# Hybrid decoder block on 8 cores: rotation angles moved into FFN1, one weight split and one half of the SSM inputs moved later

## The chip, the cores and the metric

One Trainium2 chip, all 8 NeuronCores, one launch. Every core computes the whole first feed-forward layer for all 1024 tokens (it needs the tokens ahead of its own for the recurrence) and then the rest of the block for its own 128 tokens; the cores exchange nothing. The metric is the device time of the slowest core in microseconds (us). The engines are named as in the profile: PE is TensorE's matmuls, PEld its weight loads, DVE VectorE, ACT ScalarE, POOL GpSimd, SP SyncE, which issues the weight transfers.

## The reference

The block is a pair of SwiGLU feed-forward layers around a token mixer, each with a pre-norm modulated by a conditioning vector. The mixer joins a gated short convolution and an S5 state-space layer (SSM) with a complex diagonal:

```python
h = modulate(rms_norm(x, g_ffn1), sh1, sc1)
x = x + 0.5 * gt1 * swiglu(h, w1_a, w3_a, w2_a)          # FFN1
h = modulate(rms_norm(x, g_mix), sh2, sc2)
gate_b, gate_c, v, u, glog_a, glog_b = split(h @ w_in)
y_a = (gate_b * short_conv(gate_c * v, conv_w)) @ w_conv_out
s = s5_ssm(u, ...) + d_skip * u                           # x_t = a x_{t-1} + b u_t; y = Re(c x)
s = gelu(s); s = s * sigmoid(s @ w_glu)
merged = sigmoid(glog_a) * y_a + sigmoid(glog_b) * (s @ w_ssm_out)
x = x + gt2 * (merged @ w_out)
h = modulate(rms_norm(x, g_ffn2), sh3, sc3)
x = x + 0.5 * gt3 * swiglu(h, w1_b, w3_b, w2_b)          # FFN2
return rms_norm(x, g_final)
```

The tokens are 1024, the width 1024, the feed-forward width 2816 (22 tiles of 128), the SSM width 512 with 32 groups of 64 complex states. A power of the diagonal over t tokens is a radius exp(t Re) and a rotation by the angle t Im, for which the kernel needs sine and cosine of angles reduced to one turn.

## The kernel before

The program is one list of weight **units** of 128x1024 numbers (512 KB), in the order in which PE uses them. FFN1's are `("up", 0, f)` and `("up", 1, f)` for the two halves of tile f, then, after every fourth tile, four `("down", c, q)` units of the way back, each with two output tiles m. The last tiles' two leftovers are the `("last", 5, k)` units, four output tiles each, at half the depth. Then come four `("history", 0, k)` units (the SSM input u of the older tokens), and the units of the mixer for the core's own tokens: `own_u`, `b`, `gate_a`, `gate_b`, `c` and `v`, `glu`, `ssm_out`, `conv_out`, `w_out`; then FFN2.

Matmuls in FFN1 and history are made of three products of a high and a low part. ACT copies the **high part** (`high(u)`), POOL in FFN1 and DVE from the history units on subtract it for the **low part** (`low(u)`). A history unit's `low` on DVE also adds to `u_bias_part` (two operations, L1309 and L1312) ahead of its two `w_low` operations (L1318), because there the norm's scale and shift are folded into weights and a bias. `SPLIT_WHILE[i]` lists the units that are split while unit i is worked on; for unit `("last", 5, 1)` it is history unit 1.

Each engine runs its own list, written out in the kernel as a loop over the units; semaphores join the lists. What matters here:

- **DVE in FFN1**: for `up` units of f = 2 to 15, two modulation columns (`ada_pair`), then `gated` (L1350: fg_plain, and after ACT's `fg_high` the low part, L1352); for `down` units `residual` (L1358), which adds an output tile to x. PE has two PSUM buffers for output tiles, so tile n + 2 waits for residual n.
- **The last down group** (c = 4): DVE also computes the rotation angles of four quarters (`turn_angles`, seven operations on 128x512) ahead of residuals 0, 1, 2 and 4, and `turn_powers` ahead of residuals 2, 3, 4 and 6 (the tables ANGLES_AT and POWERS_AT). Between them ACT makes radius, sine and cosine of a quarter (`turn_table`, an Exp table and a Sin table), and PE transposes the powers (L710) for ACT's `decay_copy`.
- **The last units**: DVE computes `low` of history unit 0 ahead of residuals 0 to 3 and `low` of history unit 1 ahead of residuals 4 to 7; from residual 4 on each is followed by one low part of x (`x1_low_part`, L1429, called x_low in the trace), and the last four of these follow at the end. ACT squares x, POOL adds the squares (L548).
- **The SSM on the core's tokens**: PE computes the inputs in two halves (`inputs(0)`, `inputs(1)`, L770). Both write the same four PSUM banks, so `inputs(1)` waits until DVE has read the first half (`turn_back` of quarters 0 and 1). DVE then reads the second half (quarters 2 and 3), scans (`recurrence`), rotates (`turn_forth`) and tells PE `states_ready`. PE meanwhile runs units `gate_a`, `gate_b`, `c`, `v`; `c` waits until DVE has read both halves. Then PE makes the SSM's outputs (L782), transposes b (`turn_b`, L737) and the gated values (`turn_gv`, which waits for `gate_values` and `halo_values` of DVE). Behind `states_ready` DVE first makes three low parts of `conv_out` units, then these two.

Of the kernel before, what the change touches and what calls it, by code (L numbers as in the profile page):

```python
# [20 lines left out]
ACT = mybir.ActivationFunctionType  # L21
# [4 lines left out]
P = 128  # L26
# [135 lines left out]
def low_on_pool(u):  # L162

    return u < FIRST_HISTORY
# [17 lines left out]


TURN_STEPS = 6
ANGLES_AT = ((0,), (1,), (2,), (), (3,), (), (), ())
POWERS_AT = ((), (), (0,), (1,), (2,), (), (3,), ())
TURNS_AT = ((0,), (1, 2), (3,), ())
POWERS_TURNED_AT = ((), (0,), (1, 2), (3,))
# [54 lines left out]
def block_kernel(nc, a, out):  # L243
    with ExitStack() as ctx:
# [8 lines left out]
        def sb(name, shape, offset, dt=F32):  # L253
            return nc.alloc_sbuf_tensor_at(name, shape, dt, offset=offset)
# [27 lines left out]

        turn = sb("turn", [P, 2, KP, P], rH + 32 * KB)
        decay = sb("decay", [P, 2, KP, P], rH + 48 * KB)
        angle = sb("angle", [P, 2, 4, P], rH)
        angle_whole = sb("angle_whole", [P, 2, 4, P], rH + 4 * KB)
        half_sine = sb("half_sine", [P, 2, 4, P], rH + 8 * KB)
        radius = sb("radius", [P, 2, 4, P], rH + 12 * KB)
        power = sb("power", [P, 2, 2, 4, P], rH + 16 * KB)
# [266 lines left out]
        def _(pe):  # L556
# [280 lines left out]
            for i, (kind, n, k) in enumerate(UNITS):  # L837
# [25 lines left out]
                elif kind in ("b", "gate_a", "gate_b"):  # L863
# [10 lines left out]
                        partials(1)  # L874
                    if (kind, n, k) == ("gate_a", 0, 1):
                        inputs(0)
                    if (kind, n, k) == ("gate_a", 1, 1):
                        inputs(1)
                    if (kind, n, k) == ("gate_b", 1, 1):
                        turn_s_gate()  # L880
# [63 lines left out]
        def _(act):  # L944
# [58 lines left out]
            def cosine(to, turns, scratch, told):  # L1003

                own.then(act.activation(scratch, turns, ACT.Sin, scale=TURN / 2))
                own.then(act.activation(scratch, scratch, ACT.Square))
                act.activation(to, scratch, ACT.Identity, scale=-2.0, bias=ones[:, 0:1]).then_inc(told, 1)
# [29 lines left out]
            def turn_table(quarter):  # L1037

                ks = slice(4 * quarter, 4 * quarter + 4)
                e = quarter % 2  # L1040
                act.wait_ge(S["angle_ready"], quarter + 1)
                if quarter >= 2:
                    act.wait_ge(S["power_ready"], 2 * quarter - 2)
                tau = cols[:, COL_TAU:COL_TAU + P]
                for kk in range(4):
                    act.activation(radius[:, e, kk, :], tau, ACT.Exp, scale=q["lre"][:, 4 * quarter + kk:4 * quarter + kk + 1]).then_inc(
                        S["turn_ready"], 1)
                act.activation(turn[:, 1, ks, :], angle[:, e, :, :], ACT.Sin, scale=TURN).then_inc(S["turn_ready"], 1)
                cosine(turn[:, 0, ks, :], angle[:, e, :, :], half_sine[:, e, :, :], S["turn_ready"])

            def decay_copy(n):
                quarter, part = divmod(n, 2)
# [186 lines left out]
        def _(dve):  # L1239
# [199 lines left out]
            def turn_angles(quarter):  # L1439

                ks = slice(4 * quarter, 4 * quarter + 4)
                e = quarter % 2
                tau = cols[:, COL_TAU:COL_TAU + P].rearrange("p (o n) -> p o n", o=1).to_broadcast([P, 4, P])
                if quarter == 0:

                    dve.wait_ge(S["unit_used"], LAST_UP + 1)
                elif quarter >= 2:

                    dve.wait_ge(S["turn_ready"], TURN_STEPS * (quarter - 1))
                angles(angle[:, e, :, :], angle_whole[:, e, :, :], q["phi_high"][:, ks], q["phi_low"][:, ks], tau, P)  # L1450
                dve.sem_inc(S["angle_ready"], 1)

            def turn_powers(quarter):
# [280 lines left out]
            for i, (kind, n, k) in enumerate(UNITS[:FIRST_OWN]):  # L1734
                if n == 0 and i in ADA_USE:
                    ada_pair(i)
                for u in SPLIT_WHILE[i]:
                    if not low_on_pool(u) and u >= EARLY_UNITS:
                        low(u)
                if kind == "up" and n == 0 and k == SSM_CONSTANTS_AT:  # L1740
                    ssm_constants()
                if kind == "up" and n == 1:
                    gated(i, k)
                    if i in ADA_USE:
                        ada_pair(i)
                last_group = (kind, n) == ("down", FT // GROUP_F - 1)
                if kind in ("down", "last"):
                    for j, m in DOWN_TILES[n_down:n_down + (2 if kind == "down" else 4)]:
                        if last_group:
                            part = 2 * k + m % 2  # L1750
                            for quarter in POWERS_AT[part]:
                                turn_powers(quarter)
                            for quarter in ANGLES_AT[part]:
                                turn_angles(quarter)
                        residual(n_down, m)
                        n_down += 1
                        if kind == "last" and m >= X1_LAG:
                            x1_low_part(m - X1_LAG)
                if kind == "last" and k == 1:
                    for m in range(KD - X1_LAG, KD):  # L1760
                        x1_low_part(m)
                if kind == "history":
                    if k == 0:
                        own_norm()
                    if k == 3:
                        for j in range(HISTORY):
                            u_end(j)
# [140 lines left out]
```

## Time and profile before

| | before |
|---|---|
| median of 2 runs | 1079.21 us (1078.98 to 1079.44) |
| the profiled execution | 1079.46 us |
| its span on the slowest core (core 3) | 1077.7 us |
| spans of the 8 cores | 1073.6 to 1077.7 us |
| mean granted TensorE clock of core 3 | 0.984 |
| busy: PE, PEld, DVE, ACT, POOL | 1019.5, 797.8, 545.5, 325.7, 200.5 us |
| chain that ended last | PE 88%, DVE 6%, DMA 2%, others 1% or less each |
| HBM read | 147.76 MB, 138 GB/s over the span |

The span is the time from the first to the last instruction of the profiled core; the execution's time has 1.8 us around it. All starts are in us from the start of the span. "Busy" is the time in which an engine runs instructions; matmuls overlap, so a busy PE need not be at its peak, and PEclk says which share of the full clock was granted. The chain follows, from the last instruction backwards, what released each step.

### The profile page before, as it was taken

What the parts mean: (1) busy time and instruction counts of PE and PEld (TensorE: products, weight loads), DVE (VectorE), ACT (ScalarE), POOL (GpSimd) and SP (SyncE); (2) the same over time, 40 slices, a digit from 0 to 9 for tenths busy, and PEclk for the clock granted to TensorE, in tenths of its full rate; (3) what the DMA queues carried; (4) which work ended last, traced back from release to release, by engine and by line L of the source; (5) the groups of instructions that cost most, each with busy time, mean ns of one, the idle gap of its engine ahead of it and who ended that gap; (6) DMA issues with size and microseconds to landing.
All of it is one profiled execution on the core that took longest, in us unless ns stands there. A gap on an engine that the chain in (4) does not pass through costs nothing.

```text
span 1077.7 us, 11153 instructions; the slowest of 8 cores (1073.6 to 1077.7 us)
## 1 busy us (share of the span) xinstructions
PE 1019.5 (95%) x4552; PEld 797.8 (74%) x4552; DVE 545.5 (51%) x672; ACT 325.7 (30%) x420; POOL 200.5 (19%) x97
## 2 busy tenths in 40 slices
PE   1699999999999999999999999989899999989997
PEld 1487888888888888888888888868686444567886
DVE  4883453235522574235322000195861798687995
ACT  5323111112111241011211121175531102377784
POOL 0403121212121222122222212111510330000000
PEclk9899999999999999999999999999899999999999
DMA  9853433143422335124111111112026967687990
GB/s 273 279 176 112 162 117 98 41 174 118 157 66 82 126 116 177 58 78 142 55 59 40 51 47 59 40 40 90 8 78 186 321 208 273 221 304 228 341 309 20
DMA packets 41091, 149.01 MB, mean 138 GB/s; under 512 B 4560, under 2 KB 4688, under 8 KB 41040
## 3 DMA queue, kind: packets, MB, share of 16 engines
q1 hardware_dynamic: 40464, 146.82, 40.9%
q10 hardware_dynamic: 576, 1.48, 0.5%
q8 instruction: 36, 0.59, 0.2%
q14 instruction: 15, 0.12, 0.0%
HBM read 147.76 MB, written 0.52 MB: 138 GB/s over the span
## 4 chain that ended last, share of the span: by engine, by line
PE 88%; DVE 6%; DMA 2%; SPq 1%; POOL 1%; issue 1%; ACT 1%; DVEq 0%; ACTq 0%
PE psum L590 44%; PE psum L629 20%; PE psum L560 13%; PE psum L682 7%; DMA ada_raw<-in_ada 2%; POOL w_low L515 1%; PE psum L694 1%; PE psum L753 1%; DVE angle L1244 1%; PE psum L804 1%; SPq L485 1%; DVE x_res L1358 0%; DVE u_bias_part L1312 0%; DVE angle L1250 0%; DVE w_low L1325 0%
## 5 line engine op out<-in xcount | busy, mean ns | idle before, releaser
L515 POOL TENSOR_TENSOR w_low<-raw,w_high 128x1024 fp32r<-128x1024 f32 x66 | 162.5, 2464 | 582.6 <-ACT w_high L962 582.6
L590 PE MATMUL psum<-h_high,w_high 128*128 128x512 f32 x704 | 218.1, 391 | 9.1 <-ACT h_high L987 6.5
L590 PE MATMUL psum<-h_high,w_low 128*128 128x512 f32 x704 | 218.1, 391 | 0.0
L590 PE MATMUL psum<-h_low,w_high 128*128 128x512 f32 x704 | 214.5, 391 | 0.0
L962 ACT ACTIVATE w_high<-raw 128x1024 fp32r<-128x1024 f32 x146 | 152.3, 1055 | 199.8 <-PE psum L629 148.1
L1350 DVE TENSOR_TENSOR fg_plain<-fg_plain,psum 128x1024 f32<-128x1024 f32 x22 | 26.9, 1221 | 268.0 <-PE psum L590 267.9
L590 PEld LDWEIGHTS psum<-h_high,w_high 128*128 128x128 f32 x704 | 132.5, 189 | 39.0 <-issue 8.1
L590 PEld LDWEIGHTS psum<-h_low,w_high 128*128 128x128 f32 x704 | 133.2, 189 | 27.8
L590 PEld LDWEIGHTS psum<-h_high,w_low 128*128 128x128 f32 x704 | 132.9, 189 | 27.8
L1258 DVE CUSTOM_DVE_ANT_0 ada_raw<-ada_raw,cond,cols 128x1024 f32<-128x1024 f32 x72 | 132.7, 1843 | 6.1 <-DMA ada_raw<-in_ada 2.5
L1358 DVE SCALAR_TENSOR_TENSOR x_res<-psum,gate,x_res 128x1024 f32<-128x1024 f32 x48 | 61.6, 1283 | 121.2 <-PE psum L629 119.7
L629 PE MATMUL psum<-fg_high,w_high 128*128 128x512 f32 x352 | 110.6, 396 | 7.0 <-DVE x_res L1358 6.9
L629 PE MATMUL psum<-fg_low,w_high 128*128 128x512 f32 x352 | 109.9, 394 | 0.0
L629 PE MATMUL psum<-fg_high,w_low 128*128 128x512 f32 x352 | 109.6, 393 | 0.0
L1325 DVE TENSOR_TENSOR w_low<-raw,w_high 128x1024 fp32r<-128x1024 f32 x80 | 95.2, 1221 | 17.9 <-ACT w_high L962 17.1
L682 PE MATMUL psum<-raw,h 128*128 128x512 f32 x184 | 85.1, 616 | 2.9 <-ACT h L1128 2.9
L1191 ACT ACTIVATE fg_high<-fg_plain 128x1024 fp32r<-128x1024 f32 x22 | 23.4, 1062 | 197.1 <-DVE fg_plain L1350 197.1
L629 PEld LDWEIGHTS psum<-fg_high,w_high 128*128 128x128 f32 x352 | 66.5, 191 | 22.0 <-DVE x_res L1358 4.6
L629 PEld LDWEIGHTS psum<-fg_low,w_high 128*128 128x128 f32 x352 | 67.2, 191 | 14.2
L629 PEld LDWEIGHTS psum<-fg_high,w_low 128*128 128x128 f32 x352 | 67.0, 190 | 14.1
L1186 ACT ACTIVATE fg_plain<-psum 128x1024 f32<-128x1024 f32 x22 | 22.6, 1029 | 161.8 <-PE psum L590 161.8
L682 PEld LDWEIGHTS psum<-raw,h 128*128 128x128 f32 x184 | 35.2, 196 | 46.6 <-issue 43.0
(250 smaller groups left out, 914.6 us busy)
## 6 DMA issues: line engine op xcount, KB each, us to landing
raw<-in_stream SPq DMA_DIRECT2D x198, 512.0 KB, 7.1
ada_raw<-in_ada SPq DMA_DIRECT2D x72, 512.0 KB, 5.7
x_res<-in_x SPq DMA_DIRECT2D x8, 512.0 KB, 11.5
cond<-in_cond SPq DMA_DIRECT2D x1, 512.0 KB, 15.0
b_rows<-in_b_rows ACTq DMA_DIRECT2D x1, 512.0 KB, 9.5
c_pad<-in_c_pad ACTq DMA_DIRECT2D x1, 512.0 KB, 5.7
out<-own_out SPq DMA_DIRECT2D x2, 256.0 KB, 2.0
b_in<-in_b_in ACTq DMA_DIRECT2D x1, 256.0 KB, 5.9
```

Source lines behind the costliest of these rows:

```text
L515: pool.tensor_tensor(low_, raw[RAW[u]][:, :], high.bitcast(F32), ALU.subtract).then_inc(S["w_low_pool"], 1)
L560: done = pe.matmul(to, stationary[w], moving[x], start=first and part == 0, stop=last and part == 2)
L590: last = pe.matmul(bank(to + half), w[:, rows], x[:, k, HALF * half:HALF * half + HALF], start=(k == 0 and part == 0), stop=(k == KD - 1 a ...
L629: last = pe.matmul(bank(4 + 2 * (n % 2) + half), w[:, at:at + P], x[:, (f0 + k) % FG_SLOTS, HALF * half:HALF * half + HALF], start=(k == 0 ...
L682: last = pe.matmul(bank(to)[:, 0:width], operand(k * (UNIT // width) + kk), w[:, kk * width:(kk + 1) * width], start=first and kk == 0, st ...
L962: act.activation(to, raw[RAW[u]][:, :], ACT.Copy).then_inc(S["w_split"], 1)
L1186: act.activation(fg_plain[:, k % FG_SLOTS, :], banks(4 if k == 1 else 0), ACT.Silu).then_inc(S["silu_done"], 1)
L1191: act.activation(fg_high[:, k % FG_SLOTS, :], fg_plain[:, k % FG_SLOTS, :], ACT.Copy).then_inc(S["fg_split"], 1)
L1258: dve.tensor_tensor_reduce(out=ada_raw[slot][:, :], in0=ada_raw[slot][:, :], in1=cond[:, :], scale=1.0, scalar=vec(COL_B_ADA, at_), op0=mu ...
L1325: dve.tensor_tensor(wl, raw[RAW[u]][:, :], wh.bitcast(F32), sub).then_inc(S["w_low_dve"], 1)
L1350: dve.tensor_tensor(plain, plain, banks(6 if f == 1 else 2), mul).then_inc(S["gated"], 1)
L1358: dve.scalar_tensor_tensor(out=x_res[:, m, :], in0=banks(4 + 2 * (n % 2)), scalar=gate[0][:, m:m + 1], in1=x_res[:, m, :], op0=mul, op1=ad ...
```

## The change

Three pieces of work change their place; nothing is added or left out.

1. **The angles** of the four quarters are computed on DVE ahead of `gated` of FFN1's tiles 16 to 19, no longer in the last down group. They get four buffers of their own instead of two, in the space of the modulation columns, whose last use is at f = 15. The wait for the end of FFN1's up units moves from DVE's angles to ACT's first `turn_table`, since only that writes over h.
2. **History unit 1's low part** is computed behind the four residuals of the last unit and the x_low that go with them, ahead of the remaining four x_low, and no longer ahead of these residuals.
3. **`inputs(1)`** stands behind unit `("gate_b", 0, 0)` instead of `("gate_a", 1, 1)`, three weight units later.

```diff
-ANGLES_AT = ((0,), (1,), (2,), (), (3,), (), (), ())
+ANGLES_AT_UP = (16, 17, 18, 19)
...
-        angle = sb("angle", [P, 2, 4, P], rH)
-        angle_whole = sb("angle_whole", [P, 2, 4, P], rH + 4 * KB)
+        angle = sb("angle", [P, 4, 4, P], rA)
+        angle_whole = sb("angle_whole", [P, 4, P], rA + 10 * KB)
...
-                    if (kind, n, k) == ("gate_a", 1, 1):
+                    if (kind, n, k) == ("gate_b", 0, 0):
                         inputs(1)
...
                 act.wait_ge(S["angle_ready"], quarter + 1)
+                if quarter == 0:
+
+                    act.wait_ge(S["unit_used"], LAST_UP + 1)
...
             def turn_angles(quarter):
 
                 ks = slice(4 * quarter, 4 * quarter + 4)
-                e = quarter % 2
                 tau = cols[:, COL_TAU:COL_TAU + P].rearrange("p (o n) -> p o n", o=1).to_broadcast([P, 4, P])
-                if quarter == 0:
-
-                    dve.wait_ge(S["unit_used"], LAST_UP + 1)
-                elif quarter >= 2:
-
-                    dve.wait_ge(S["turn_ready"], TURN_STEPS * (quarter - 1))
-                angles(angle[:, e, :, :], angle_whole[:, e, :, :], q["phi_high"][:, ks], q["phi_low"][:, ks], tau, P)
+                angles(angle[:, quarter, :, :], angle_whole[:, :, :], q["phi_high"][:, ks], q["phi_low"][:, ks], tau, P)
                 dve.sem_inc(S["angle_ready"], 1)
...
                 for u in SPLIT_WHILE[i]:
-                    if not low_on_pool(u) and u >= EARLY_UNITS:
+                    if not low_on_pool(u) and (kind, k) != ("last", 1):
                         low(u)
                 if kind == "up" and n == 0 and k == SSM_CONSTANTS_AT:
                     ssm_constants()
+                if kind == "up" and n == 0 and k in ANGLES_AT_UP:
+                    turn_angles(ANGLES_AT_UP.index(k))
...
                             for quarter in POWERS_AT[part]:
                                 turn_powers(quarter)
-                            for quarter in ANGLES_AT[part]:
-                                turn_angles(quarter)
                         residual(n_down, m)
                         n_down += 1
                         if kind == "last" and m >= X1_LAG:
                             x1_low_part(m - X1_LAG)
                 if kind == "last" and k == 1:
+                    for u in SPLIT_WHILE[i]:
+                        low(u)
                     for m in range(KD - X1_LAG, KD):
                         x1_low_part(m)
```

On DVE, this is the start of the last down group in the kernel before: the seven angle operations of a quarter ahead of the first residual and again ahead of the second.

```order
L1244 TENSOR_TENSOR angle<-cols,phi_high 128x512
L1247 TENSOR_SCALAR angle_whole<-angle 128x512
L1250 SCALAR_TENSOR_TENSOR angle<-angle_whole,angle 128x512
L1244 TENSOR_TENSOR angle_whole<-cols,phi_low 128x512
L1244 TENSOR_TENSOR angle<-angle,angle_whole 128x512
L1247 TENSOR_SCALAR angle_whole<-angle 128x512
L1250 SCALAR_TENSOR_TENSOR angle<-angle_whole,angle 128x512
L1358 SCALAR_TENSOR_TENSOR x_res<-psum,gate_174,x_res 128x1024
```

In the changed kernel DVE has the whole of that group, from the last tile's fg_low to its last residuals, in these rows (lines have moved by three or four):

```order
L1355 TENSOR_TENSOR fg_low<-fg_plain,fg_high 128x1024
L1361 SCALAR_TENSOR_TENSOR x_res<-psum,gate_174,x_res 128x1024 x2
L1458 TENSOR_TENSOR power<-turn,radius 128x512 x2
L1361 SCALAR_TENSOR_TENSOR x_res<-psum,gate_174,x_res 128x1024
L1458 TENSOR_TENSOR power<-turn,radius 128x512 x2
L1361 SCALAR_TENSOR_TENSOR x_res<-psum,gate_174,x_res 128x1024
L1458 TENSOR_TENSOR power<-turn,radius 128x512 x2
L1361 SCALAR_TENSOR_TENSOR x_res<-psum,gate_174,x_res 128x1024 x2
L1458 TENSOR_TENSOR power<-turn,radius 128x512 x2
L1361 SCALAR_TENSOR_TENSOR x_res<-psum,gate_174,x_res 128x1024 x2
```

The angles are gone from it; residuals and powers are left. Each block of seven now stands in FFN1, ahead of fg_plain of its tile. DVE's two last units stood like this before:

```order
L1358 SCALAR_TENSOR_TENSOR x_res<-psum,gate_174,x_res 128x1024 x4
L1312 SCALAR_TENSOR_TENSOR u_bias_part<-raw_94,mod,u_bias_part 128x512 x2
L1318 SCALAR_TENSOR_TENSOR w_low_129<-raw_94,scale_172,w_high_119 128x512 x2
L1358 SCALAR_TENSOR_TENSOR x_res<-psum,gate_174,x_res 128x1024
L1429 TENSOR_TENSOR x_low<-x_res,h_high 128x896
L1358 SCALAR_TENSOR_TENSOR x_res<-psum,gate_174,x_res 128x1024
L1429 TENSOR_TENSOR x_low<-x_res,h_high 128x896
```

and stand like this now, up to the last four x_low:

```order
L1361 SCALAR_TENSOR_TENSOR x_res<-psum,gate_174,x_res 128x1024 x5
L1432 TENSOR_TENSOR x_low<-x_res,h_high 128x896
L1361 SCALAR_TENSOR_TENSOR x_res<-psum,gate_174,x_res 128x1024
L1432 TENSOR_TENSOR x_low<-x_res,h_high 128x896
L1361 SCALAR_TENSOR_TENSOR x_res<-psum,gate_174,x_res 128x1024
L1432 TENSOR_TENSOR x_low<-x_res,h_high 128x896
L1361 SCALAR_TENSOR_TENSOR x_res<-psum,gate_174,x_res 128x1024
L1432 TENSOR_TENSOR x_low<-x_res,h_high 128x896
L1315 SCALAR_TENSOR_TENSOR u_bias_part<-raw_94,mod,u_bias_part 128x512 x2
L1321 SCALAR_TENSOR_TENSOR w_low_129<-raw_94,scale_172,w_high_119 128x512 x2
L1432 TENSOR_TENSOR x_low<-x_res,h_high 128x896 x4
```

Here raw_94 is history unit 1's weight: its u_bias_part and w_low have moved from ahead of the fifth residual to behind the fourth x_low. On PE the mixer's units 108 and 109 (raw, `gate_a` 1, k = 0 and 1) are followed by three more units (raw_93 to raw_95: `gate_a` 1, k = 2 and 3, and `gate_b` 0, k = 0) ahead of the second half of the inputs:

```order
 L682 MATMUL psum<-raw_108,h_85 128x512 x2
 L682 MATMUL psum<-raw_109,h_85 128x512 x2
-L770 MATMUL psum<-u_rows,b_rows 128x128 x16
 L682 MATMUL psum<-raw_93,h_85 128x512 x2
 L682 MATMUL psum<-raw_94,h_85 128x512 x2
 L682 MATMUL psum<-raw_95,h_85 128x512 x2
+L770 MATMUL psum<-u_rows,b_rows 128x128 x16
 L682 MATMUL psum<-raw_96,h_85 128x512 x2
 L682 MATMUL psum<-raw_92,h_85 128x512 x2
```

Nothing else on PE has moved; ACT, POOL and SP keep their order.

## Rows read from the trace of the kernel before

**Rows 1.** Who TensorE (PE) waited for, 690 to 870: total, times, longest us

```profile
PE psum L629 <- DVE x_res L1358: 6.9, 3, 3.6
PE psum L770 <- DVEq L1587: 4.2, 1, 4.2
```

**Rows 2.** Stretches: length, busy us (instructions) of PE, PEld, DVE, ACT, POOL, clock, DMA share, GB/s

```profile
698.50:751.33 52.83, 49.44 (x225) 40.41 (x224) 39.54 (x46) 33.59 (x52) 9.93 (x4) 0.97 0.14 42
725.00:730.00 5.00, 4.97 (x15) 4.00 (x16) 3.98 (x6) 4.92 (x8) 0.00 (x0) 0.66 0.01 3
751.33:779.43 28.10, 24.48 (x97) 19.76 (x97) 23.79 (x19) 17.13 (x32) 12.75 (x5) 0.88 0.13 53
...
864.32:913.01 48.69, 48.69 (x192) 19.61 (x196) 42.13 (x77) 5.17 (x7) 7.93 (x6) 0.96 0.65 228
904.26:915.36 11.10, 11.10 (x101) 5.50 (x101) 6.36 (x7) 6.15 (x9) 0.00 (x0) 1.00 0.77 271
```

**Rows 3.** Chain in order of time: start, length in us, work and count

```profile
546.13 43.52 PE psum L629 x192
...
737.80 1.75 PE psum L710 x16
...
771.32 8.12 PE psum L629 x24
...
791.08 28.73 PE psum L560 x126
...
834.62 7.06 PE psum L682 x16
...
864.32 1.31 PE psum L770 x32
865.62 18.88 PE psum L682 x40
...
913.01 1.82 PE psum L782 x64
914.83 1.02 PE psum L737 x8
```

**Rows 4.** DVE in order of time: start, length, work, [idle before <-releaser]

```profile
546.23 1.22 DVE L1350 TENSOR_TENSOR fg_plain<-fg_plain,psum 128x1024 f32<-128x1024 f32 x1 [13.28 <-PE psum L590]
...
702.05 2.88 DVE L1244 TENSOR_TENSOR angle<-cols,phi_high 128x512 f32<-128x512 f32 x1
...
708.07 0.69 DVE L1250 SCALAR_TENSOR_TENSOR angle<-angle_whole,angle 128x512 f32<-128x512 f32 x1
```

**Rows 5.** ACT in order of time: the first table load, a whole turn table

```profile
701.84 1.28 ACT L1046 ACT_TABLE_LOAD   x1
...
714.99 1.28 ACT L1046 ACT_TABLE_LOAD   x1
...
720.73 0.72 ACT L1007 ACTIVATE turn<-half_sine,ones 128x512 f32<-128x512 f32 x1
```

**Rows 6.** DVE in order of time, in the two last units

```profile
763.49 5.13 DVE L1312 SCALAR_TENSOR_TENSOR u_bias_part<-raw,mod,u_bias_part 128x512 f32<-128x512 f32 x2
768.54 1.53 DVE L1318 SCALAR_TENSOR_TENSOR w_low<-raw,scale,w_high 128x512 fp32r<-128x512 f32 x2
...
771.18 1.08 DVE L1429 TENSOR_TENSOR x_low<-x_res,h_high 128x896 fp32r<-128x896 f32 x1
...
773.38 3.23 DVE L1429 TENSOR_TENSOR x_low<-x_res,h_high 128x896 fp32r<-128x896 f32 x1
```

**Rows 7.** GpSimd (POOL) in order of time, the same stretch

```profile
762.87 2.40 POOL L548 TENSOR_TENSOR square_sum<-square_sum,x_square 128x1024 f32<-128x1024 f32 x1 [0.31 <-ACT x_square L1020]
```

**Rows 8.** DVE in order of time, SSM inputs and behind the states

```profile
865.67 0.69 DVE L1582 TENSOR_TENSOR turned<-psum,turn 128x512 f32<-128x512 f32 x1 [1.47 <-PE psum L770]
...
870.28 0.68 DVE L1244 TENSOR_TENSOR product<-psum,turn 128x512 f32<-128x512 f32 x1
...
905.50 3.50 DVE L1325 TENSOR_TENSOR w_low<-raw,w_high 128x1024 fp32r<-128x1024 f32 x3 [1.24 <-ACT w_high L962]
```

More of the change, by code:

```diff
@@ L1047, in turn_table @@
                         S["turn_ready"], 1)
-                act.activation(turn[:, 1, ks, :], angle[:, e, :, :], ACT.Sin, scale=TURN).then_inc(S["turn_ready"], 1)
-                cosine(turn[:, 0, ks, :], angle[:, e, :, :], half_sine[:, e, :, :], S["turn_ready"])
+                act.activation(turn[:, 1, ks, :], angle[:, quarter, :, :], ACT.Sin, scale=TURN).then_inc(S["turn_ready"], 1)
+                cosine(turn[:, 0, ks, :], angle[:, quarter, :, :], half_sine[:, e, :, :], S["turn_ready"])
             def decay_copy(n):
```

## The prediction

> **What bounds the kernel now.** I read the page's chain of work that ended last first: it runs over TensorE (PE) for most of its length, so a change pays only where PE stands still or runs slowly. So the next view is who PE waited for, over the stretch that the diff touches (690 to 870 us): 6.9 us on the residuals of VectorE (DVE), in three waits of which the longest is 3.6, and 4.2 us in one wait at the second half of the SSM inputs [rows 1]. Third, busy time and granted clock by stage: in the last full down group (698.50 to 751.33) PE idles 3.4 us and the clock is at 0.66 in one stretch of 5 us; in the two "last" units (751.33 to 779.43) it idles 3.6 and the mean clock is 0.88 [rows 2]. 1.00 is 2.4 GHz and 0.50 is 1.2 GHz, the two levels that are mixed in these means; PE had waited just before each of the slow stretches. Last, the chain in order of time gives the pace that the same work has where nothing disturbs it [rows 3]. PE's 11.1 us of waits and the slow matmuls behind them are all that the change can win.
>
> **Angles into FFN1.** An undisturbed down group is 192 matmuls in 43.52 us; the last one also has 32 transposes of powers, at 1.75 us for 16, so 3.5: together 47.0. It took 52.83 [rows 2, 3]. What held it stands on DVE: a quarter of the angles is seven operations on 128x512, the first quarter from 702.05 to 708.76 (6.7 us, one operation stretched to 2.88), one to each of the first residuals, which PE awaits two tiles later [rows 4]. Without them the group loses its 5.8 us. **I take 5.8**; bounds 0 (another wait takes over) and 5.8.
>
> The angles still cost DVE some 20 us, now ahead of fg_plain of f = 16 to 19. There DVE idled 13.28 us ahead of f = 16 [rows 4], with modulation columns still in front of it, which f = 17 to 19 no longer have; so a quarter of 4.5 (6.7 with the stretched operation at its twin's 0.69) to 6.7 us lies inside. Were that cover gone, fg_plain, the split behind it and then PE would be late by the excess.
>
> What is late next in the down group is ScalarE (ACT). A turn table takes 6.5 us, from its first table load at 714.99 to its last operation's end at 721.45; ACT was free for the first at 701.84 and then sat waiting for the angles [rows 5]. Begun at once, the tables end near 708, 717, 723.5 and, behind two decay copies and a split, 733. Powers 0 to 3 (2.4 us each on DVE) stand ahead of residuals 2, 3, 4 and 6, whose tiles PE ends at 714.8, 720.3, 726.6 and 739.3 (5.44 us a tile from 698.5, plus transposes). Powers 1, the nearest, ends at 719.4, and PE needs a residual only a tile after the next has begun, so ACT has about 4 us to spare. The row has a table load at 1.28 us with the next activation straight behind it. The Trainium skill ("ScalarE: Activation LUTs", What ACT_TABLE_LOAD costs) puts a drain behind each switch, 2.66 us in all. By that, an estimate, four tables would take 11 us longer, the transposes of the powers would wait 2 to 3 us for ACT, and the sum would be near 1069; the row decides here.
>
> **History unit 1's low part.** The two last units are 96 matmuls of the same kind, half a group: 21.8 us, where the stretch took 28.10 [rows 2, 3]. 3.6 of the 6.3 lost is PE's wait for residual 4, which stood behind u_bias (5.13 us for the pair) and w_low (1.53) [rows 6]; 2.7 is the slow clock behind it: 24 matmuls in 8.12, at full pace 5.44 [rows 3]. **I take 6.3** off.
>
> What is late next: the low part now ends the row of DVE, and history unit 1 needs it. Let T be the start of the fifth tile (2.72 us each). PE reaches history at T + 10.9 and unit 1 another 11.65 later (779.43 to 791.08, with the statistics between [rows 2, 3]): T + 22.5. DVE has residual 7 at T + 12.1, then one x1_low (1.0), and u_bias and w_low of history unit 1, two operations each of one shape (1.53 a pair, undisturbed [rows 6]): T + 16.1. So 6.4 us are free. But GpSimd's (POOL's) additions of 2.40 us run in this stretch: u_bias's first operation began at 763.49, inside the addition of 762.87 to 765.27, and the x1_low at 773.38 took 3.23 where the one before took 1.08 [rows 6, 7]. Three more x_low and this u_bias can each meet an addition, and what is left of one then is on average some 1.5 us: four holds, 6 us, T + 22. **I charge 0.3**; bounds 0, and with all five additions left (12 us) in series T + 28.1, 5.6 us late, with 2.7 of slow clock behind it: 8.3.
>
> Up to here PE is 11.8 us early, and all that follows is released by PE, so DVE's SSM work and the weight loads move with it.
>
> **SSM inputs.** PE waited 4.2 us there, because DVE ends its reads of the first half at 865.67 - 1.47 = 864.2 [rows 1, 8]; behind it 40 matmuls took 18.88 us, at 7.06 for 16 it is 17.65 [rows 3]. So 5.4 us is the most there is. On the old clock: three weight units of 1.77 us (7.06 / 4) now come first, so PE, which had stopped at 864.3 - 4.2 = 860.1, arrives at 865.4, after DVE's 864.2: no wait. Its inputs take 1.1 (1.31 less the slow clock [rows 3]), so DVE gets its second half at 866.5 instead of 865.6 [rows 8] and is 0.9 late from there. Three more gate units bring PE to 871.8, where c waits until DVE has read the second half: 870.96 + 0.9 = 871.9 [rows 8], no loss. PE comes to the output matmuls at 913.01 - 5.4 = 907.6; the states, ended at 904.26 before (DVE's next row begins 1.24 later [rows 8]), are there at 905.2. What stops PE comes behind them: the transposes of gv need three low parts, gate values and halo values of DVE. From 904.26 to 915.36 DVE was busy 6.36 us [rows 2] and waited 1.24 for ACT's first split [rows 8]; the rest it waited for PE. Packed: 7.6 us, so 912.8. PE, after outputs and the transposes of b (1.82 and 1.02 [rows 3]), is there at 910.4 and waits 2.4. It resumes at 912.8 where before it was 915.8 (914.83 + 1.02): 3.0 won. The two shorter waits of the down group, 3.3 us together, were followed by the slow stretch of 725 to 730 [rows 1, 2], which costs 5 x 0.34 = 1.7. **I take 1.3** (3.0 - 1.7), the wait with such a stretch behind it; bounds 0 and 5.4.
>
> **Sum.** 5.8 + 6.3 - 0.3 + 1.3 = 13.1 us. The profiled execution took 1079.46 us, its span 1077.7, 0.25 above the median 1079.21. 1079.46 - 13.1 = 1066.4; on the median 1066.1. **I predict 1066 us**, 1.2% less.
>
> **Rivals.**
> - *DVE is no limit behind the states*: all 5.4 us come home. For it: DVE had 3.5 us idle there. Against it: packed, it still ends after PE. 1079.5 - 17.2 = 1062.3. Chance 0.12.
> - *The third part only moves its wait* (at c, at the transposes of gv, or to weights). For it: DVE is 0.9 late, and meets PE at c within 0.1. Against weights: from 864 to 913 the DMA engines are busy 0.65 of the time [rows 2], so loads wait there for buffers that PE frees, and not PE for loads. 1079.5 - 11.8 = 1067.7, a slow stretch more 1069. Chance 0.18.
> - *POOL holds DVE ahead of history unit 1.* For it [rows 6, 7], against it the 6.4 us. Two holds more than I count are 4.8 - 0.4 = 4.4 late; with 0 to 2.7 of slow clock 1070 to 1073. The Trainium skill ("SBUF — State Buffer", Who interferes with whom) has VectorE with two SBUF inputs and a reading GpSimd exclude each other for a whole instruction, whoever comes first; the stretched rows agree, and by it this rival turns on the order in which they start. Chance 0.12.
> - *ACT's tables hold the down group*: half of the first term goes, 1069. Against it: 4 us to spare. Chance 0.05.
> - *Slower than before*: fg_plain stands behind the angles, and PE's second unit of f + 1 waits for it. Cover: 13.28 [rows 4] and one unit of 10.9 (48 matmuls at 43.52 / 192), so from 24 us a quarter PE stops, and at 24 + 13.1 / 4 = 27 us the gain is gone; at 30 the time would be 1066.4 + 4 x 6 = 1090. The longest quarter took 6.7. Chance 0.03.
>
> **How the numbers follow.** The forecast (1065 to 1067) has 0.50, the rivals the rest. 1062 to 1071 takes in the first two, ACT, and a third of POOL's, and leaves out about 0.12. A measurement of this kernel tells about 2% from no change, here 21.6 us. More than 17.2 isn't there to win, so faster by that is 0.01; slower 0.02; within 0.97.
>
> **What would show it.** Right: eight residuals 5.44 us apart in the last down group, without an idle PE; four blocks of seven angle operations ahead of fg_plain; no wait of PE at residual 4 and the history 12 us earlier, at about 767; no wait at the SSM inputs, and a new one of 2 to 3 us at the transposes of gv. Wrong: PE waiting for powers or decay copies before 746, for w_low at history unit 1 near 779, at c for DVE's reads, or for a weight in the mixing stage.

## The result and the profile after

The changed kernel takes 1067.93 us (median of 7 runs, 1066.74 to 1068.85) against 1079.12 of the kernel before (6 runs): a ratio of 0.9893, 95% interval 0.9881 to 0.9905, 11.2 us less. That is within the range of 1062 to 1071, and 0.9 us above the 1065 to 1067 that the sum of the steps allowed itself. The profiled execution took 1067.59 us, 11.9 less than the profiled one of before. Executions in which some core's mean granted clock was below 0.98 are left out: four of experiments 2 and 4 (1188 to 1224 us), two of the kernel before beside them, and all of some later experiments, gathered in one section, beside which the kernel before itself took 1148 to 1160 us.

The page of the changed kernel: span, busy time of the engines, share of the chain by engine.

```profile
span 1065.8 us, 11154 instructions; the slowest of 8 cores (1062.2 to 1065.8 us)
PE 1015.2 (95%) x4552; PEld 794.5 (75%) x4552; DVE 546.0 (51%) x672; ACT 325.8 (31%) x420; POOL 199.6 (19%) x97
PE 89%; DVE 5%; DMA 2%; ACT 1%; issue 1%; POOL 1%; SPq 1%; DVEq 0%; ACTq 0%
```

Busy times are as before (DVE 545.5 then, 546.0 now): nothing was left out, only moved. What changed is whom PE waits for. The same view as [rows 1], from 690 to the start of FFN2:

```profile
PE psum L682 <- ACT h L1131: 3.3, 1, 3.3
PE psum L727 <- DVE halo_tok L1478: 2.1, 1, 2.1
...
PE psum L682 <- DVEq L1583: 0.3, 1, 0.3
```

The 6.9 us on residuals and the 4.2 at the SSM inputs are gone. New is one wait of 2.1 us at the transposes of gv (L727). The 0.3 is at unit `c`; the 3.3 for h is in the norm ahead of FFN2 and was there before too, at 2.9 on the slowest core of that kernel. The stretches that answer to [rows 2], columns as there; the third follows the wait at gv:

```profile
698.13:745.22 47.09, 47.09 (x226) 39.39 (x225) 19.45 (x18) 33.84 (x52) 10.23 (x4) 1.00 0.23 67
745.22:767.11 21.89, 21.89 (x98) 17.95 (x97) 16.38 (x14) 15.65 (x30) 10.71 (x5) 1.00 0.07 26
...
901.98:908.81 6.83, 6.83 (x15) 3.47 (x15) 5.94 (x19) 2.24 (x3) 0.00 (x0) 0.50 0.20 70
```

The last down group is now 47.09 us with PE busy from end to end at full clock, and the two last units are 21.89. The price of the new wait is in the third row: 6.83 us in which PE was granted half its clock. Last, the chain in order of time, as in [rows 3]:

```profile
698.13 21.76 PE psum L629 x96
...
745.22 21.88 PE psum L629 x96
767.11 9.52 PE psum L560 x42
...
778.75 28.73 PE psum L560 x126
...
839.64 1.10 PE psum L770 x32
840.74 12.21 PE psum L682 x28
852.96 1.15 PE psum L770 x32
...
900.18 0.14 issue
900.32 0.19 PE psum L727
...
904.37 9.13 PE psum L682 x16
...
925.22 4.14 PE psum L560 x18
```

Both halves of the inputs (L770) now run back to back with the units around them, without a gap. The `glu` units and the next two of `gate_b` (L682 x16 at 904.37) take 9.13 us where 16 such matmuls take 7.06 undisturbed.

For the sum by stage two more marks of the kernel before are needed, where its transposes of gv and its `conv_out` units begin, from the same view:

```profile
915.85 0.15 PE psum L727
...
937.70 4.14 PE psum L560 x18
```

PE's stages in the two profiled executions, each on its slowest core (core 3 before, core 7 after), as differences of the starts of such rows (outputs of the states: 913.01 before [rows 3], 895.16 after, shown further down):

| stage of PE | before | after | won | predicted |
|---|---|---|---|---|
| start of the span to the last down group | 698.50 | 698.13 | 0.4 | 0 |
| last down group and last units, to history | 80.93 | 68.98 | 11.95 | 11.8 |
| history to the outputs of the states | 133.58 | 128.05 | 5.5 | 5.4 |
| outputs to the transposes of gv | 2.84 | 5.16 | -2.3 | -2.4 |
| transposes of gv to `conv_out` | 21.85 | 24.90 | -3.05 | -1.7 |
| `conv_out` to the end of the span | 140.0 | 140.58 | -0.6 | 0 |
| sum | | | 11.9 | 13.1 |

The first four rows came within 0.4 us. The fifth is the miss.

### The profile page after: what moved, and what is told of

Read it like the earlier page. It is cut to its first block, busy times and chain, and to the rows that moved or that the text cites. A ratio compares the mean times of both kernels' runs of the same rounds, so it can differ in the third digit from the quotient of the medians.

```text
span 1065.8 us, 11154 instructions; the slowest of 8 cores (1062.2 to 1065.8 us)
## 1 busy us (share of the span) xinstructions
PE 1015.2 (95%) x4552; PEld 794.5 (75%) x4552; DVE 546.0 (51%) x672; ACT 325.8 (31%) x420; POOL 199.6 (19%) x97
## 4 chain that ended last, share of the span: by engine, by line
PE 89%; DVE 5%; DMA 2%; ACT 1%; issue 1%; POOL 1%; SPq 1%; DVEq 0%; ACTq 0%
PE psum L590 44%; PE psum L629 22%; PE psum L560 13%; PE psum L682 6%; DMA ada_raw<-in_ada 2%; DVE states L1590 1%; POOL w_low L515 1%; PE psum L753 1%; ACT w_high L962 0%; SPq L485 0%; DVE product L1247 0%; PE psum L710 0%; DVE w_low L1328 0%; DVE c_out L1247 0%; DVE turned L1247 0%
## 5 line engine op out<-in xcount | busy, mean ns | idle before, releaser
L682 PE MATMUL psum<-raw,h 128*128 128x512 f32 x184 | 84.0, 607 | 3.6 <-ACT h L1131 3.3
L1194 ACT ACTIVATE fg_high<-fg_plain 128x1024 fp32r<-128x1024 f32 x22 | 23.4, 1062 | 197.5 <-DVE fg_plain L1353 197.5
L682 PEld LDWEIGHTS psum<-raw,h 128*128 128x128 f32 x184 | 34.5, 193 | 46.6 <-issue 42.5
## 6 DMA issues: line engine op xcount, KB each, us to landing
b_rows<-in_b_rows ACTq DMA_DIRECT2D x1, 512.0 KB, 10.9
```

Of the source, the lines that this page charges most:

```text
L682: last = pe.matmul(bank(to)[:, 0:width], operand(k * (UNIT // width) + kk), w[:, kk * width:(kk + 1) * width], start=first and kk == 0, st ...
L1194: act.activation(fg_high[:, k % FG_SLOTS, :], fg_plain[:, k % FG_SLOTS, :], ACT.Copy).then_inc(S["fg_split"], 1)
```

## Experiment 1: the change without its third part

```diff
-                    if (kind, n, k) == ("gate_b", 0, 0):
+                    if (kind, n, k) == ("gate_a", 1, 1):
                         inputs(1)
```

> The change without its third part: inputs(1) stands behind gate_a 1, k = 1, as before. My theory: the third part is worth almost nothing, because its 5.4 us come back as a wait at the transposes of gv and a slow stretch behind it. Then this kernel is within 1 us of the whole change: 1079.1 - 12.3 = 1066.8 to 1068, with a wait of 4.2 us at the second half of the inputs and none ahead of the transposes of gv. Rival: the third part brought its 1.3 us or more and the missing 1.5 us went elsewhere; then this kernel is at 1069 or above.

Measured: 1068.96 us (1068.61 to 1069.19, 4 runs), ratio 0.9906 (0.9892 to 0.9919) to the kernel before, 10.1 us less. So parts one and two make nearly all of the gain, and the third adds 1.0 us on top of them, where the prediction took 1.3. The run was expected at 1066.8 to 1068, with a third part worth almost nothing; it came 1.0 us above that, just short of the 1069 at which the rival began. The intervals of the two ratios overlap, but the cores of the two profiled executions agree: PE takes 158.6 to 159.3 us from history to `conv_out` here and 156.3 to 157.8 in the changed kernel, 1.5 less on average over the eight, of which 0.4 is lost again behind `conv_out`. Its waits, its chain behind the wait, and the stretch with the slow clock, on its slowest core:

```profile
PE psum L770 <- DVEq L1583: 4.2, 1, 4.2
```

```profile
852.49 2.09 PE psum L770 x32
854.58 19.39 PE psum L682 x40
```

```profile
851.79:858.62 6.83, 6.13 (x37) 3.65 (x38) 4.23 (x7) 0.00 (x0) 4.33 (x5) 0.50 0.77 297
```

and the same stretch on the slowest core of the kernel before:

```profile
865.20:868.61 3.41, 3.41 (x16) 1.64 (x9) 2.62 (x5) 0.00 (x0) 1.95 (x3) 0.50 0.93 382
```

The wait at the inputs is the one of before, 4.2, but what follows it is dearer: inputs and 40 matmuls take 21.5 us here and 20.2 in [rows 3]. The slow stretch at this wait is 6.83 us on all eight cores of this run; in the profiled execution of before it is 3.41 on four cores, its slowest (core 3, from 865.2) among them, and 6.83 on four. PE of this run is 11.9 us early at history and 10.3 at the end; 1.3 of the 1.6 us between are lost here.

## Experiment 2: the third part alone

The kernel before, with only `inputs(1)` moved:

```diff
-                    if (kind, n, k) == ("gate_a", 1, 1):
+                    if (kind, n, k) == ("gate_b", 0, 0):
                         inputs(1)
```

> Only inputs(1) moved three units later. My theory: its wait goes to the transposes of gv, with a slow stretch behind it: 1078 to 1079.1, no difference within 1 us, PE waiting 2 to 2.5 us for halo_tok instead of 4.2 at the inputs. Rival (all of the 5.4 us come home): 1073.7.

Measured: 1078.3 us (median of 9, 1077.95 to 1079.35), ratio 0.9997 (0.9987 to 1.0006): no gain that can be told from none, as expected. Waits of PE, and the slow stretch, on its slowest core:

```profile
PE psum L629 <- DVE x_res L1358: 6.9, 3, 3.6
...
PE psum L727 <- DVE halo_tok L1482: 2.2, 1, 2.2
```

```profile
913.15:919.98 6.83, 6.83 (x19) 3.77 (x19) 5.39 (x15) 3.24 (x4) 0.00 (x0) 0.50 0.21 83
```

The wait of 4.2 at the inputs is gone and one of 2.2 at the transposes of gv is there, as in the changed kernel; it does not come from parts one and two. The stretch behind it is 6.83 us at half clock on five cores and 3.41 on three. PE then takes 24.0 to 24.1 or 22.8 us from the transposes of gv to `conv_out`, against 21.4 on every core of before: 2.6 to 2.7 or 1.5 us lost. On its own the third part exchanges a wait of 4.2, with its slow matmuls, for one of 2.2 with a slow stretch of its own.

## Experiment 3: the angles alone

The change with its second and third parts undone:

```diff
-                    if not low_on_pool(u) and (kind, k) != ("last", 1):
+                    if not low_on_pool(u) and u >= EARLY_UNITS:
                         low(u)
...
-                    for u in SPLIT_WHILE[i]:
-                        low(u)
                     for m in range(KD - X1_LAG, KD):
```

> Only the angles moved into FFN1. My theory: the last down group loses its 5.8 us and nothing else moves: 1079.1 - 5.8 = 1073.3, ratio 0.9946. PE still waits 3.6 us for residual 4 in the last unit, and 4.2 us at the inputs. Rival (the two parts share one queue, so that the low part eats what the angles give): 1076 or more.

Measured: 1074.0 us (1073.53 to 1074.79, 5 runs), ratio 0.9953 (0.9941 to 0.9966), 5.1 us less, against the 5.8 of the step. PE's waits on its slowest core (core 1), then three stretches of that core, the first of them the last down group, then one of core 3, which ended 2.9 us earlier (1069.3 against 1072.2):

```profile
PE psum L770 <- DVEq L1583: 4.2, 1, 4.2
PE psum L629 <- DVE x_res L1361: 3.6, 1, 3.6
```

```profile
697.32:744.41 47.09, 47.09 (x225) 39.41 (x225) 19.46 (x18) 33.84 (x52) 10.21 (x4) 1.00 0.22 64
904.00:911.78 7.78, 7.78 (x106) 5.25 (x95) 5.41 (x11) 6.22 (x8) 0.00 (x0) 1.00 0.86 257
911.78:915.19 3.41, 3.41 (x6) 1.33 (x5) 3.38 (x14) 1.00 (x1) 0.00 (x0) 0.50 0.01 5
```

```profile
911.00:915.00 4.00, 4.00 (x11) 1.78 (x10) 3.89 (x15) 1.83 (x3) 0.00 (x0) 1.00 0.30 71
```

Of the three waits on residuals that of 3.6 at the fifth tile of the last units is left, as it should be, since part two is what takes it away. The down group takes 47.09 us, 5.7 less than the 52.83 of before, as forecast. What is missing from 5.8 at the end is lost behind it, and on some cores only. Cores 1, 2, 5 and 7 have a slow stretch from about 911 on and end between 1071.0 and 1072.2; cores 0, 3, 4 and 6 have none there and end between 1068.3 and 1069.3. From the transposes of gv to `conv_out` the first four take 23.05 us and the others 21.4, so 1.7 of the difference lie there. And ahead of it PE did not wait: it was busy for the whole 7.78 us, with the outputs of the states and the small transposes. So at this place the clock can fall without a wait.

## Experiment 4: the low part alone

The kernel before, with only history unit 1's low part moved behind the residuals (the second part's lines of the diff, nothing else).

> Only history unit 1's low part moved behind the last residuals. My theory: the wait for residual 4 and the slow clock behind it go, 6.3 us: 1079.1 - 6.3 = 1072.8, ratio 0.9942; PE still waits 3.3 us in the last down group. Rival (the wait goes to history unit 1, whose low part then ends within a microsecond of its use): 1075 or more, with a PE wait for w_low.

Measured: 1075.0 us (median of 5, 1072.46 to 1075.55), ratio 0.9958 (0.9944 to 0.9972), some 4 us less where 6.3 were expected. The time is the rival's, but its mechanism is not there: no wait stands at history unit 1. PE's waits on its slowest core (core 6, 1073.2 us) up to 900, then three stretches of that core, the second of them the two last units, then the first stretch on the fastest core (core 2, 1066.7 us):

```profile
PE psum L770 <- DVEq L1587: 4.2, 1, 4.2
...
PE psum L629 <- DVE x_res L1358: 3.2, 2, 2.2
```

```profile
724.26:727.67 3.41, 3.29 (x8) 2.65 (x9) 2.39 (x4) 3.33 (x6) 0.00 (x0) 0.50 0.02 5
750.62:772.48 21.86, 21.86 (x97) 17.94 (x97) 16.32 (x14) 15.66 (x30) 10.66 (x5) 1.00 0.16 43
...
959.78:970.02 10.24, 6.77 (x18) 4.02 (x17) 5.58 (x11) 6.96 (x23) 0.00 (x0) 0.50 0.21 82
```

```profile
722.00:727.00 5.00, 4.93 (x22) 4.10 (x23) 3.97 (x6) 4.92 (x8) 0.00 (x0) 1.00 0.01 3
```

The wait at the fifth residual is removed as forecast, and the two last units take 21.86 us where they took 28.10: 6.2 of the step's 6.3 are there, on the slowest core too. What is missing at the end is lost behind them: 1.7 us between the transposes of gv and `conv_out`, behind a slow stretch of 3.41 us at the place where experiment 3 has one, and 0.8 behind `conv_out`, each against the slowest core of before. Both cores wait 3.2 us in the down group; on one the clock falls behind it, on the other it stays at 1.00. Between 690 and 975 core 6 has 20.5 us at half clock (3.41 + 3.41 + 3.41 + 10.24) and core 2 has 6.8 (3.41 twice). Of the 6.5 us between the ends of the two, 1.5 arise in the down group, 1.7 behind the transposes of gv and 1.0 behind `conv_out`, at the stretches that core 2 does not have or has shorter; the other 2.3 lie ahead of the down group, in work that the edit does not touch.

## Experiments without an answer

Whether the 3.05 us behind the wait at gv hang on that wait was to be settled by more edits; none of them has a time that can be compared. Each stands here with what was expected of it.

The inputs one weight unit earlier, behind `("gate_a", 1, 3)`:

> The change, with the second half of the SSM inputs one weight unit earlier (behind gate_a 1, k = 3; in the change behind gate_b 0, k = 0). My theory: the third part is worth the wait at the inputs less what PE loses behind the states, and its one weight unit too many makes DVE late. One unit is 1.77 us: PE comes to the inputs at about DVE's end of reading the first half and waits 0 to 0.6 us; DVE gets its second half about 1.2 us earlier, so the wait at the transposes of gv shrinks from 2.1 to about 1 us, and the slow stretch of the clock behind it shrinks or goes. 1064 to 1066.5 us, ratio 0.986 to 0.988. Rival (what stops PE behind the states does not hang on when DVE gets its second half): wait at gv stays 2.1, time 1067.5 to 1069.

Gate and halo values ahead of the low parts on DVE, with c copied ahead of the high parts on ACT:

```diff
-                for u in first_splits[0:3]:
-                    high(u)
                 c_copies()
-                for u in first_splits[3:5]:
+                for u in first_splits[0:5]:
                     high(u)
...
-                for u in first_splits[0:3]:
-                    low(u)
                 for n in range(2):
                     gate_values(n)
                 for n in range(2):
                     halo_values(n)
                 skipped()
-                for u in first_splits[3:5]:
+                for u in first_splits[0:5]:
                     low(u)
```

> The change, with DVE's gate values and halo values ahead of the three low parts behind the states (and ACT's c copies ahead of its first high parts). My theory: PE's wait at the transposes of gv and the slow stretch behind it are DVE's packed work behind the states, of which the three low parts are 3.5 us. Without them in front the wait of 2.1 us goes, and the slow stretch with it (two stretches of 3.4 us at 0.5 on the slowest core, 3.4 us lost): 1062 to 1064.5 us, ratio 0.984 to 0.987. Rival A (PE was held by the states, not by what DVE does behind them): the wait moves to the transposes or outputs, 1067 to 1068. Rival B (the low parts are missed instead): a new wait at the conv_out units of 2 us or more, 1067 to 1070.

The first two edits together:

> Both of the two edits together: inputs one unit earlier, and gate and halo values ahead of the three low parts. My theory: once the wait at gv is gone, the place of the inputs is worth only the wait of 0 to 0.6 us in front of them, so the time is that of the gate-values edit alone within 1 us: 1062 to 1064.5. Rival (the states end too late for PE's outputs in the change, and earlier inputs help by themselves): 1 us or more below the gate-values edit alone.

The trace of the second edit shows one thing about the order of work. PE comes to `glu` and waits for ACT's GELU (in order of time, core 0):

```profile
924.37 5.87 PE L682 MATMUL psum<-raw,s_rows 128*128 128x512 f32 x8 [1.77 <-ACT s_rows L1107]
```

On ACT the GELU stood behind all five high parts, which now came after the late copies of the halo. So in this execution the edit brings a wait of its own, 1.8 to 2.0 us on every core. The next one keeps its order of DVE and moves the GELU too: two high parts, c copies, GELU, then the other high parts:

```diff
-                for u in first_splits[0:3]:
+                for u in first_splits[0:2]:
                     high(u)
                 c_copies()
-                for u in first_splits[3:5]:
-                    high(u)
                 act.wait_ge(S["s_summed"], NT)
                 act.activation(s_rows[:, :, :], s_rows[:, :, :], ACT.Gelu_apprx_tanh).then_inc(S["s_done"], 1)
-                for u in first_splits[5:6]:
+                for u in first_splits[2:6]:
                     high(u)
```

> The change, with another order of DVE and ACT behind the states: DVE makes gate values, halo values and the skip sum before all five low parts (in the change behind three of them), ACT copies c behind two high parts and makes the GELU of the SSM rows before the other three high parts. My theory: what stops PE at the transposes of gv is DVE's packed work behind the states, of which the three low parts are 3.5 us, and the GELU must move along or it is missed next. DVE then ends the halo values near 898 (after: 900.2) where PE arrives at 898.2: the wait of 2.1 us goes to 0 to 0.5, and the slow stretch behind it (901.98 to 908.81 at 0.5 on the slowest core, 3.4 us lost) goes or shrinks: 1062 to 1065 us, ratio 0.984 to 0.987. Rival A: the wait moves to the GELU (PE waits for s_rows 1 to 2 us) and the slow stretch stays: 1067 to 1068.5. Rival B: the wait goes, but the clock falls later in the mixing stage all the same: 1066 to 1067.

In the trace of that edit PE waits for the GELU on no core. Last, the wait filled with work of no use, with the order of DVE left alone:

```diff
             def turn_gv():
 
+                pe.wait_ge(S["c_copied"], 2)
+                for _ in range(5):
+                    pe.matmul(bank(0), ident[:, :], b_tok[:, 0:512], start=True, stop=True)
                 pe.wait_ge(S["gv_ready"], 2)
```

> The change, with five matmuls of 128x512 that compute nothing of use (2.2 us at full clock) on PE in the wait ahead of the transposes of gv. The order of DVE and the end of the wait stay as they are; only PE's idle time becomes work. My theory: the slow clock behind the wait follows PE's standing still, so it goes or shrinks while the resumption of PE stays at the same time: 1064 to 1066 us, ratio 0.986 to 0.988, and the mixing stage behind it at full clock. Rival (the slow stretch comes from the place in the program, or from the total wait on DVE): the stretch at 0.5 stays, 1067.5 to 1068.5.

In the filler's trace PE does not wait at gv, but neither does it in that of the first of these edits, which has no filler, so that shows nothing. The filler was run once more and the edit with the GELU twice more, with nearly the same expectations and no comparable time either. Whether one of these orders beats the changed kernel stays open, and so does how much of the slow stretch belongs to the wait and how much to the small matmuls around it.

## Why the prediction was right, and where not

**Angles into FFN1: right.** 47.0 us were forecast for the group without them, and it takes 47.09. DVE's residuals come 5.44 us apart, 6.3 and 7.2 where PE's transposes stand between, and wait for PE, not PE for them. DVE in order of time, as in [rows 4]: fg_plain behind a block of angles, and the first two residuals:

```profile
545.92 1.22 DVE L1353 TENSOR_TENSOR fg_plain<-fg_plain,psum 128x1024 f32<-128x1024 f32 x1 [8.62 <-PE psum L590]
...
703.61 1.28 DVE L1361 SCALAR_TENSOR_TENSOR x_res<-psum,gate,x_res 128x1024 f32<-128x1024 f32 x1 [1.44 <-PE psum L629]
709.05 1.28 DVE L1361 SCALAR_TENSOR_TENSOR x_res<-psum,gate,x_res 128x1024 f32<-128x1024 f32 x1 [4.16 <-PE psum L629]
```

The 8.62 us of idle time ahead of fg_plain are the least that is left of its cover with a block in front; the other three have 11.5 us and more. The rival that ends slower than before needed a quarter longer than that cover.

ACT's tables come as worked out, at 708.3, 716.7, 723.1 and 731.5 (forecast: near 708, 717, 723.5 and 733). ACT in order of time, the second table's first load and what follows it, and the end of the last:

```profile
710.19 1.28 ACT L1049 ACT_TABLE_LOAD   x1
711.49 1.28 ACT L1049 ACTIVATE radius<-cols,lre 128x128 f32<-128x128 f32 x4
...
730.82 0.72 ACT L1007 ACTIVATE turn<-half_sine,ones 128x512 f32<-128x512 f32 x1
```

The load takes 1.28 us and the next activation begins 1.30 after the load's start. The Trainium skill ("ScalarE: Activation LUTs", What ACT_TABLE_LOAD costs) has a drain behind each switch, 2.66 us in all; with it, an estimate, the four tables would have been some 11 us longer. This trace doesn't agree: eight loads stand there with the next operation straight behind.

**The low part: right, and its charge of 0.3 was not there.** The two last units take 21.89 us (21.8 forecast), and history begins at 767.11 (about 767). DVE in order of time, as in [rows 6]:

```profile
760.08 2.74 DVE L1432 TENSOR_TENSOR x_low<-x_res,h_high 128x896 fp32r<-128x896 f32 x1
...
772.65 3.68 DVE L1315 SCALAR_TENSOR_TENSOR u_bias_part<-raw,mod,u_bias_part 128x512 f32<-128x512 f32 x2
776.25 1.53 DVE L1321 SCALAR_TENSOR_TENSOR w_low<-raw,scale,w_high 128x512 fp32r<-128x512 f32 x2
777.70 4.09 DVE L1432 TENSOR_TENSOR x_low<-x_res,h_high 128x896 fp32r<-128x896 f32 x4
```

and POOL, as in [rows 7]:

```profile
759.46 2.41 POOL L548 TENSOR_TENSOR square_sum<-square_sum,x_square 128x1024 f32<-128x1024 f32 x1 [0.32 <-ACT x_square L1020]
...
772.59 2.41 POOL L548 TENSOR_TENSOR square_sum<-square_sum,x_square 128x1024 f32<-128x1024 f32 x1 [0.81 <-ACT x_square L1020]
```

The low part ends at 777.78, 21.6 us after the fifth tile's start at 756.2 (767.11 - 10.9), where T + 22 was taken; PE needs it at 778.75, T + 22.5. So about 1.0 us was to spare, and the rival in which POOL's additions hold it up stayed that close to deciding. The holds are as worked out: the four x_low beside an addition take 2.10 to 2.74 us, the last four, behind POOL's last addition, 4.09 together. The Trainium skill ("SBUF — State Buffer", Who interferes with whom) has a VectorE instruction with two SBUF inputs contend with a reading GpSimd for a port pair that is an exclusive lock. These rows agree: the x_low that begins at 760.08, inside the addition of 759.46 to 761.87, takes 2.74 us against 1.02, and ends 0.95 behind the addition.

**SSM inputs: each step but the last.** No wait at the inputs, PE 5.5 us earlier at the outputs (5.4), 0.3 at `c` (0.1). DVE's work from the end of the states (892.69) to the end of the halo values (900.18) is 7.5 us (7.6), and the wait is 2.13 (2.4). PE in order of time around it:

```profile
895.16 2.00 PE L782 MATMUL psum<-turned,c_out 128*32 128x128 f32 x64
897.09 1.09 PE L737 MATMUL psum<-ident,b_tok 128*128 128x128 f32 x8
900.32 0.19 PE L727 MATMUL psum<-ident,halo_tok 2*128 2x2 f32 x1 [2.13 <-DVE halo_tok L1478]
```

PE stands 3.2 us better there than before (3.0 won was the forecast). **The step that failed is "3.0 won minus 1.7 slow stretch".** It took one slow stretch, of the size seen behind the shorter waits of the down group [rows 2]. The changed kernel has 6.83 us at half clock there on seven of its eight cores, and 3.41 only on core 4, which is also the core that ends first (1062.2 us). From the transposes of gv to `conv_out` those seven take 24.1 to 24.4 us and core 4 takes 22.9, where every core of before takes 21.4: 2.7 to 3.1 us lost, or 1.6. On the slowest core the loss is 3.05 us, not 1.7, so of the 3.2 won there only 0.15 is left against the profiled execution of before. That fits experiment 2, where no gain could be told. But that execution's slowest core is one of the four with the short stretch at the inputs: over all eight cores the way from history to `conv_out` took 158.4 us on average before and takes 157.5 now, 0.9 less. Experiment 1 shows why the third part brings 1.0 in the changed kernel: without it, parts one and two have the wait at the inputs with 6.83 of slow clock at it on every core, so the change also gives back a dearer stretch than [rows 3] showed.

**The rest**, 0.6 us, is lost behind `conv_out`, where no step of the prediction stands: PE waits 3.3 instead of 2.9 us for h and has 6.8 us of slow clock behind that wait where before it had 3.4 behind it and 3.4 ahead; why, no run here shows.

**The rivals.** That all 5.4 us of the third part come home is excluded by the wait at gv. That it only moves its wait, at 1067.7 to 1069, is what comes nearest: the wait moved to where the prediction put it, but at that rival's price. ACT's tables, POOL and fg_plain decided nothing. The median lies where it does because two steps were sized down to undisturbed rows of the same work, which hold on every core: from the last down group to history all eight take 69.0 us now. What they replace was read from the slowest core alone; before, the eight took 78.4 to 81.3, as the slow stretches differ, so 11.8 is the gain of a core that met long ones. It came out because the slowest core before was such a core; cores 5 and 7 of the same execution had 9.4 to 9.6 to gain. To that extent the agreement is luck. The third step was sized from one observed slow stretch, which does not hold on every core.

## What to carry to other kernels

Work that is moved out of a waiting engine's way can be priced to within a few tenths of a microsecond of its stage, if the same work stands undisturbed elsewhere in the trace and what is late next is worked out with its margin. A wait that is exchanged for a shorter one must be priced with the slow clock behind both, from the view of all cores: here 4.2 for 2.1 us was worth nothing that could be told alone and 1.0 us within the change. The slowest core's time is then also a matter of how many slow stretches it meets, so a difference of 1 or 2 us between two kernels is read from all eight cores before it is given a cause.

## What was not expected of the hardware

The granted clock fell to 0.50 for 3.41, 6.83 or 10.24 us at a time, and the same wait was followed by different lengths on cores that run the same program. 3.2 us of waiting in the down group left the clock at 1.00 on one core and brought 3.41 us at 0.50 on another (experiment 4); the 4.2 at the inputs brought 3.41 us on four cores and 6.83 on four in the profiled execution of before. And in experiment 3 it fell on four of eight cores behind outputs and small transposes for which PE had waited for nothing. It accounts for much of what the ends of the cores of one run differ by, 4.2 of 6.5 us between two cores of experiment 4, but not for all. The length goes with the moment at which the clock falls. At the wait of 4.2 us, on the 32 cores of before and of experiments 1, 3 and 4, the stretch is 6.83 us wherever it begins 0.36 us or more before PE goes on, and 3.41 wherever it begins later. Behind the wait at gv, on the 16 cores of the changed kernel and of experiment 2, it is 6.83 us where it begins up to 2.04 us after PE went on, and 3.41 from 2.28 on. What sets that moment, which differs between cores that run the same program, was not found.
